# The first four key pages of a paged cache, gathered after the query rows are kept

### What does this kernel compute?

```python
def split_inputs(x, w_in):
    qa, ka, va, qr, kr, vr, gr, ga, gb = jnp.split(x @ w_in, IN_OFFSETS, axis=-1)
    ...
# in reference(), for the sample group
k_past = cache_k[l][page_table].reshape(n_dec, PAST_LEN, DA_HEADS, 2 * DA_HEAD_DIM)
v_past = cache_v[l][page_table].reshape(n_dec, PAST_LEN, DA_HEADS, DA_V_DIM)
k_all = jnp.concatenate([k_past, ka.astype(k_past.dtype)], axis=1)
v_all = jnp.concatenate([v_past, va.astype(v_past.dtype)], axis=1)
oa = diff_post(diff_attention(qa, k_all, v_all, q_pos_s, k_pos_s, lam), da_subln_g[l], lam_init)

def diff_attention(q, k, v, q_pos, k_pos, lam):
    s = jnp.einsum('bqhmd,bkhmd->bhmqk', q, k, preferred_element_type=jnp.float32) * (DA_HEAD_DIM ** -0.5)
    ...
```

### Which lines change?

GpSimd waits for the first count of `q_kept` before it issues the first four gathers of key pages. Nothing else is edited; the last four gathers stand behind `scored` as before.

```diff
             pool.wait_ge(index_set, 1)
+            pool.wait_ge(q_kept, 1)
             for g in range(4):
                 gather(io["cache_k"], key_page(g), k_in[g // 4], g)
             pool.wait_ge(scored, 1)
             for g in range(4, PAGES):
                 gather(io["cache_k"], key_page(g), k_in[g // 4], g)
```

### What did one profiled run look like?

The page is one execution under the profiler, slowest core; times in us unless marked ns, Lnnn a source line. Parts: engine busy times, 40 slices in busy tenths (PEclk is TensorE's granted clock), DMA queues, the critical chain, the costliest instruction groups (busy, mean ns, idle before and its releaser), DMA issues.

```text
span 785.5 us, 13509 instructions; the slowest of 8 cores (779.5 to 785.5 us)
## 1 busy us (share of the span) xinstructions
PE 738.2 (94%) x5510; PEld 649.3 (83%) x5510; DVE 517.7 (66%) x722; ACT 402.6 (51%) x623; POOL 70.3 (9%) x52
## 2 busy tenths in 40 slices
PE   6999999999999999999799997999999899799995
PEld 6998999999999999999799984678899755466653
DVE  5668888888883433232875474764433969899995
ACT  5346555556652322122544444644463866688873
POOL 0000000000000000000534564020100000000000
PEclk9999999999999999999999999999999989899998
DMA  8313322233322843331533849975785999799960
GB/s 256 131 55 108 108 85 87 98 108 108 108 108 67 273 145 108 108 108 54 144 108 108 100 126 326 322 237 181 175 244 191 327 320 342 240 309 333 344 246 15
DMA packets 26958, 136.76 MB, mean 174 GB/s; under 512 B 5120, under 2 KB 6656, under 8 KB 12876
## 3 DMA queue, kind: packets, MB, share of 16 engines
q1 hardware_dynamic: 23728, 125.66, 49.5%
q0 software_dynamic: 2592, 9.18, 4.1%
q10 hardware_dynamic: 576, 1.05, 0.5%
HBM read 134.45 MB, written 1.43 MB: 173 GB/s over the span
## 4 chain that ended last, share of the span: by engine, by line
PE 75%; DVE 12%; DMA 5%; ACT 4%; issue 3%; SPq 1%; DVEq 0%; ACTq 0%
PE ps L457 30%; PE ps L1635 17%; PE ps L480 16%; PE ps L1811 4%; DVE w_lo L413 4%; DMA w_raw<-in_gr 2%; DMA w_raw<-in_down 2%; ACT w_hi L410 2%; PE ps L1831 1%; PE ps L1834 1%; DMA w_raw<-in_qr 1%; DVE prod L1221 1%; DVE prod L1208 1%; SPq L640 1%; ACT hh L765 1%
## 5 line engine op out<-in xcount | busy, mean ns | idle before, releaser
L413 DVE TENSOR_TENSOR w_lo<-w_raw,w_hi 128x1024 fp32r<-128x1024 f32 x116 | 143.2, 1248 | 117.5 <-ACT w_hi L410 117.2
L410 ACT CAST w_hi<-w_raw 128x1024 fp32r<-128x1024 f32 x116 | 120.3, 1047 | 148.2 <-PE ps L457 98.0
L386 DVE TENSOR_TENSOR a_lo<-w_raw,a_hi 128x512 fp32r<-128x512 f32 x108 | 73.3, 688 | 23.3 <-ACT a_hi L383 21.3
L1635 PE MATMUL ps<-xh,a_hi 128*128 128x258 f32 x288 | 82.2, 286 | 4.8 <-ACT u_kept L768 4.8
L413 DVE TENSOR_TENSOR w_lo<-w_late,w_hi 128x1024 fp32r<-128x1024 f32 x66 | 78.8, 1221 | 9.7 <-ACT w_hi L410 9.5
L1635 PE MATMUL ps<-xl,a_hi 128*128 128x258 f32 x288 | 80.9, 284 | 0.5 <-ACT u_kept L773 0.5
L1635 PE MATMUL ps<-xh,a_lo 128*128 128x258 f32 x288 | 81.3, 282 | 0.0
L1635 PE MATMUL ps<-t_lo_x,a_hi 128*128 128x258 f32 x288 | 81.2, 282 | 0.0
L383 ACT CAST a_hi<-w_raw 128x512 fp32r<-128x512 f32 x108 | 65.5, 618 | 30.4 <-DVE w_raw L1141 11.7
L410 ACT CAST w_hi<-w_late 128x1024 fp32r<-128x1024 f32 x66 | 68.2, 1048 | 19.6 <-PE ps L480 16.8
L457 PE MATMUL ps<-xh,w_hi 128*128 128x258 f32 x320 | 67.2, 292 | 9.8 <-DVE w_lo L1082 7.3
(11 more groups left out here) (327 smaller groups left out, 1630.2 us busy)
## 6 DMA issues: line engine op xcount, KB each, us to landing
w_raw<-in_up SPq DMA_DIRECT2D x29, 1024.0 KB, 6.0
w_raw<-in_down SPq DMA_DIRECT2D x15, 1024.0 KB, 7.1
w_late<-in_up SPq DMA_DIRECT2D x13, 1024.0 KB, 8.2
w_late<-in_down SPq DMA_DIRECT2D x8, 1024.0 KB, 11.6
xT<-in_x SPq DMA_DIRECT2D x16, 258.0 KB, 9.5
w_raw<-in_ka SPq DMA_DIRECT2D x4, 1024.0 KB, 4.9
w_raw<-in_qa SPq DMA_DIRECT2D x4, 1024.0 KB, 6.5
w_raw<-in_gr SPq DMA_DIRECT2D x4, 1024.0 KB, 13.8
```

What stands on the lines that cost most here:

```text
L386: nc.vector.tensor_tensor(low, src, high.bitcast(F32), ALU.subtract).then_inc(*((lo_split, FIRST["down1"] - 2 * HEAD) if end else (op_lo, 1)))
L410: nc.scalar.copy(high, raw).then_inc(hi_split, 1)
L413: nc.vector.tensor_tensor(low, raw, high.bitcast(F32), ALU.subtract).then_inc(lo_split, 1)
L1635: mm = nc.tensor.matmul(ps[:, bank, 0:HALF], w[:, k], m[:, k], start=start and k == 0 and pas == 0, stop=k == KD // 2 - 1 and pas == 2, sk ...
```

### What were the times without the change?

| what | value |
|---|---|
| median time of three runs | 786.98 us |
| profiled execution: time, span of its slowest core (core 2) | 787.36 us, 785.5 us |
| spans of cores 0 to 7 | 779.5, 779.7, 785.5, 783.0, 780.6, 784.0, 780.9, 780.0 us |
| granted TensorE clock of the cores, share of full speed | 0.982 to 0.988 |
| busy on core 2: PE, DVE, ACT, POOL | 94%, 66%, 51%, 9% |
| software queue (gathers, two tables), whole span of core 2 | 9.18 MB |
| core 2, 466 to 478 us: DMA busy share, PE busy | 0.89, 12.00 of 12 us |
| core 2, 478 to 488 us | 0.97, 8.18 of 10 us |
| core 2, 488 to 502 us | 1.01, 10.34 of 14 us |
| core 2, 502 to 515 us | 0.77, 13.00 of 13 us |

### Faster or slower?

The edit cost 0.74% of the run time.

The kernel after the change took 793.19 us (792.81 to 794.15) beside 786.66 us: a ratio of 1.0074 with a 95% interval of 1.0053 to 1.0094. By the ratio it is slower by 5.8 us (the two medians lie 6.5 us apart), and it lies above the range, which ends at 791.0. In some executions, also of the kernel before, the cores of a die ran at a lower granted clock and the time was 2 to 8% longer; the ratios, the core spans and the time of the run with all ga loads held leave these out. The mean span of a core, taken over the eight cores, was 789.4 us in the four executions after the change, beside 782.4 us in 17 of the kernel before.

What follows compares the result with a forecast made beforehand. Bound first by transfers, then by TensorE waiting on them: the early-gate gain is waited away, the last page lands 1.8 us later, counted as 1.2 us, so 786.98 + 1.2 = 788.2 us, range 784.8 to 791.0.

Steps and rivals of the forecast that it cites:

- The direction: Whole kernel: slower, since the last page lands later; slower 0.45, within 0.2% 0.33, faster 0.22.
- the lateness of the last page: Last key page before its scores: engines idle for 0.6 MB of moved page bytes, so it lands 1.8 us later.
- The credit: Transfers ahead of the query copy's end: weight loads take over perhaps 0.9 of the 1.5 MB of pages moved away.
- The weights that pass ahead: Weight loads beside the pages: held by three places, taking over perhaps 0.9 MB; no byte goes away.
- The gain at the first gates: First gate weights: most of a 5.09 us wait goes, TensorE reaches the first page scores perhaps 2 to 4 us earlier.
- The allowance for the slowest core: Core 2, the slowest, shows no wait for a page, so 1.2 us is counted where the last page lands 1.8 later.

### Why the prediction missed on the size

**The cause.** Held back until the query rows are kept, all eight key pages pass while the weight loads also run and the queues are full. Between the end of the query copy and the scores of the last four pages the software queue moves 4.19 MB on every core instead of 2.7 to 2.8. At some 0.32 to 0.33 MB a us, before and after, those scores start 35.0 to 38.0 us behind the copy instead of 29.6 to 31.6. TensorE waits 3.5 to 6.6 us for the last four pages on the eight cores, and on four of them another 1.5 to 3.9 us for the first four. With the first two gathers put back to their old place the kernel took 787.6 us beside 787.3 before the change; with the gathers late, but the third load of the `ga` weights and the `va` weights behind it held until the pages had landed, 789.0 us beside 787.5; with the change alone 793.2. (TensorE uses `ga` and `va` only behind the last page scores.) So the loss comes from the pages' bytes in that stretch, and most of it goes away when weights that are needed later are kept from passing ahead of them.

**The direction was right**: the prediction said that the last page sets the end of this stretch, that on core 0 it had no room before the change, and that it would land later. On core 0 the last scores started 0.04 us behind the landing before the change, and TensorE's matmuls had stopped for 0.1 us ahead of them.

**The step that failed is the lateness of the last page.** The prediction moved 1.5 MB of pages behind the query copy, let the weights take over 0.9 MB of the room that this left, and charged the other 0.6 MB, 1.8 us. The 1.5 MB was nearly right (1.44 on core 1, 1.38 on core 0). The credit was wrong. On core 0 the weights took over more than 0.9 MB: 2.30 MB of them passed in the 12 us up to the end of the query copy instead of 1.09. By the prediction's rule that leaves 0.17 MB of pages, 0.5 us; but behind the copy only 0.24 MB of weights less passed (6.96 instead of 7.20), and the delay was 4.7 us. On core 1 0.59 MB more weights passed ahead of the copy's end (1.79 less 1.20) and another 0.91 MB more behind it, and the delay was 7.2 us. Weights that pass early empty their places early, and the next weights are asked for early: on core 0 the third ga load was issued 21.6 us behind the copy instead of 26.4. Room that the weights took over was lost to the pages. The delay was 4.3 to 7.6 us on the eight cores.

**The weights that pass ahead were held constant in the prediction.** A va load was issued before the last page had landed on every core; before the change, behind it. That shows the page's lateness more than an earlier load: on core 1 it was issued 33.4 us behind the copy, and 31.7 us before the change. Holding the third ga load and the va loads until the pages had landed took 1.88 MB from the weights ahead of the last page (8.10 less 6.22), and the last scores of core 1 began 33.6 us behind the copy instead of 37.7. The same hold in the kernel before gave 787.1 us beside 787.5, no change. In a kernel whose gathers were released 6 us earlier than the change does, the last scores of core 0 started 3.9 us later still, behind 0.80 MB more weights.

**The gain at the first gates didn't last.** The 5.09 us that the prediction counted there is ScalarE's wait for weights; TensorE's own was 3.7 us on core 2 and 1.0 to 3.7 us on the eight cores. It fell to at most 1.0 us, but TensorE started the first page scores 23.0 to 25.7 us behind the query copy, against 22.8 to 24.8 before, and not 2 to 4 us earlier. On core 1 it waited 4.4 us for a result that VectorE makes behind the splits of the next gate weights, which came late beside the pages. On cores 0, 2, 5 and 6 it was ready 2.3 to 4.2 us earlier than before, and then waited 1.5 to 3.9 us for the first four pages, whose date the prediction left out.

**A term was missing**: the clock. Behind the wait TensorE's granted clock is 0.50 on core 1, and the last page scores take 3.64 us where they took 1.95. It comes on top of the wait; a kernel that kept TensorE busy with 16 matmuls that nothing reads got the scores back to 1.95 us on core 1, and shortened the mean span of a core from 789.4 to 787.8 us, but its time, 793.7 us, can't be told from that of the change.

**The allowance for the slowest core** (1.2 us instead of 1.8, since core 2 showed no wait before) had no ground: the slowest core after is another one, core 1, and core 2 now waits 5.9 us for pages, 1.5 of it for the first four.

### What carries over to other kernels?

When a transfer is moved later into a stretch where the queues are full, charge all its bytes at the rate of that stretch, and don't credit the room it leaves to the others: they use it to run further ahead, and their next loads stand in front of the moved one. Here the 1.4 MB of pages moved are worth 4.2 us at 0.33 MB a us, and the last scores started 4.3 to 7.6 us later. Count, up to the moment the data is needed, what each queue moves; delay a transfer only as far as it still lands while its reader is busy (with two pages of these four delayed the kernel took 787.6 us beside 787.3, with all four it lost 5.8 us). Holding the other queue back helps only with loads that are needed later: with the third ga load and those behind it held the kernel took 789.0 us, with all three ga loads held 793.7.

### What did the runs show of the hardware?

The two queues move side by side, whichever bytes are needed first: before the change the software queue moved 2.75 of 9.94 MB on core 1 between the query copy and the last page scores, after it 4.19 of 12.29 MB: 28% and 34% of the bytes. The Trainium skill, "DMA: Bandwidth & Descriptors", section "Queues, rings and completion order", says that an engine goes round robin between the queues that have work; the two queues moving side by side here agrees with that.

An indirect gather issued beside VectorE's splits took 4.84 us on GpSimd, where the seven others of that core took 0.94 to 1.56 us; it ended 0.90 us behind the last of the four splits, which were back to back and read two tiles each. In the kernel before, the fourth gather took 5.66 us on core 2 beside four such splits and ended 0.82 us behind the last. By the Trainium skill, "SBUF — State Buffer", section "Who interferes with whom", a VectorE instruction with two inputs in SBUF contends with a GpSimd instruction that reads SBUF; the trace agrees for the gather, which reads its row numbers there. The 4.84 us were measured in a kernel that released the gathers 6 us earlier than the change does; its first page bytes came only some 2 us earlier, and it took 794.2 us, no less than with the change.
